# Expert units of one head by 128 tokens instead of four heads by 32 tokens, with the residual seeded into the sum banks

**Profile.** The page is one execution under the profiler, slowest core; times in us unless marked ns, Lnnn a source line. Parts: engine busy times, 40 slices in busy tenths (PEclk is TensorE's granted clock), DMA queues, the critical chain, the costliest instruction groups (busy, mean ns, idle before and its releaser), DMA issues.

```text
span 1826.5 us, 21618 instructions
## 1 busy us (share of the span) xinstructions
PE 1366.8 (75%) x7080; PEld 550.5 (30%) x7080; DVE 1169.7 (64%) x2705; ACT 597.3 (33%) x1530; POOL 551.0 (30%) x633
## 2 busy tenths in 40 slices
PE   8999999988874545698678865776787765655566
PEld 7856666653430010122122221221232210101011
DVE  5831334277776777656786647767877577677764
ACT  2421011124342323433443323433443333333332
POOL 2001232023332333322433224322342333333331
PEclk9999999999996676799777878897898977666677
DMA  9048697559999999999999999999999999999997
GB/s 358 5 176 345 204 373 263 230 211 419 420 420 419 417 415 417 420 417 409 417 392 418 416 418 406 419 417 416 384 410 418 420 421 421 421 422 418 418 421 292
DMA packets 118194, 681.29 MB, mean 373 GB/s; under 512 B 11790, under 2 KB 13970, under 8 KB 50114
## 3 DMA queue, kind: packets, MB, share of 16 engines
q0 software_dynamic: 78336, 553.68, 73.6%
q1 hardware_dynamic: 39745, 126.23, 18.0%
HBM read 678.30 MB, written 1.05 MB: 372 GB/s over the span
## 4 chain that ended last, share of the span: by engine, by line
DMA 37%; PE 29%; DVE 13%; ACT 4%; issue 3%; DVEq 3%; POOL 2%; ACTq 1%; POOLq 0%
DMA big<-in_peer_uv,expert 33%; PE ps L662 7%; DVE big L675 6%; PE ps L1900 6%; PE ps L1889 6%; PE ps L824 5%; DMA normed<-in_peer_uv,expert 5%; DVEq L528 2%; POOL big L634 2%; PE ps L647 2%; DVE residual L722 1%; ACT placed L706 1%; ACT L706 1%; ACT placed L710 1%; ACT L683 1%
## 5 line engine op out<-in xcount | busy, mean ns | idle before, releaser
L662 PE MATMUL ps<-big,placed 128*32 128x512 f32 x1992 | 596.1, 795 | 393.9 <-ACT placed L710 391.8
L675 DVE CUSTOM_DVE_ANT_0 big<-big,ps 128x1024 f32<-128x1024 f32 x498 | 595.7, 1219 | 340.4 <-DMA big<-in_peer_uv,expert 322.9
L634 POOL DMA_INDIRECT big<-in_peer_uv,expert x498 | 473.8, 951 | 1016.7 <-PE ps L662 855.9
L706 ACT ACTIVATE placed<-sel,dots 128x32 f32<-128x32 f32 x512 | 163.5, 319 | 797.2 <-DVE dots L675 789.6
L662 PEld LDWEIGHTS ps<-big,placed 128*32 128x32 f32 x1992 | 80.8, 122 | 820.5 <-ACT placed L710 734.7
L824 PE MATMUL ps<-big 128*128 128x512 f32 x384 | 187.2, 624 | 2.5 <-DVE big L1129 1.4
L710 ACT ACTIVATE placed<-placed,gate 128x32 f32<-128x32 f32 x512 | 164.6, 321 | 35.4 <-issue 0.3
L1900 PE MATMUL ps<-big,sc 128*128 128x512 f32 x256 | 115.5, 595 | 0.0
L1889 PE MATMUL ps<-ua,big 128*128 128x256 f32 (+1 forms) x512 | 110.4, 370 | 2.9 <-PEq L75 2.9
L824 PEld LDWEIGHTS ps<-big 128*128 128x128 f32 x384 | 69.8, 196 | 116.6 <-issue 108.7
L1889 PEld LDWEIGHTS ps<-ua,big 128*128 128x128 f32 x512 | 94.1, 194 | 27.8 <-issue 17.7
(11 more groups left out here) (371 smaller groups left out, 1280.2 us busy)
## 6 DMA issues: line engine op xcount, KB each, us to landing
big<-in_mlp_w SPq DMA_DIRECT2D x16, 2048.0 KB, 15.9
big<-in_peer_wq SPq DMA_DIRECT2D x2, 8192.0 KB, 26.9
big<-in_w_kv SPq DMA_DIRECT2D x32, 512.0 KB, 14.2
big<-in_peer_wq SPq DMA_DIRECT2D x32, 512.0 KB, 13.2
big<-in_w_in SPq DMA_DIRECT2D x5, 2048.0 KB, 17.8
big<-in_peer_uv,expert POOLq DMA_INDIRECT x530, 15.0
big<-in_w_q SPq DMA_DIRECT2D x16, 512.0 KB, 14.0
big<-in_w_o SPq DMA_DIRECT2D x16, 512.0 KB, 10.3
```

The costliest lines, as they stand in the source:

```text
L634: nc.gpsimd.indirect_dma_start(out=pair_row(n), out_offset=None, in_=rows, in_offset=bass.IndirectOffsetOnAxis(ap=expert[:, n // TOPK % DE ...
L662: last = nc.tensor.matmul(acc[r:r + TOK, :], placed[:, n % RING, :], pair_row(n)[:, D + BANK * half:D + BANK * (half + 1)], start=(opens a ...
L675: nc.vector.tensor_tensor_reduce(out=row, in0=row, in1=rows_x, scale=1.0, scalar=0.0, op0=ALU.mult, op1=ALU.add, accum_out=dots[:, u % 2, ...
L706: a.activation(to, sel32[:], ACT.Gelu, scale=dots[:, u % 2, k:k + 1])
```

**Timings so far.**

- time, median of 3 runs: 1830.41 us (1829.29 to 1832.8)
- span of the profiled execution: 1826.5 us
- PE (TensorE matmul) busy: 1366.8 us, 75%
- DVE (VectorE) busy: 1169.7 us, 64%
- ACT (ScalarE) busy: 597.3 us, 33%
- POOL (GpSimd) busy: 551.0 us, 30%
- gathers, share of the 16 DMA engines' time: 73.6%, 553.68 MB
- chain that ended last: DMA 37%, PE 29%, DVE 13%

**Task.**

```python
PEER_HEADS = 8
PEER_N_KEYS = 128
PEER_TOPK = 16
...
        s = jnp.einsum('bthpc,hpnc->bthpn', q, sub_keys,
                       preferred_element_type=jnp.float32)
        top_s, top_i = lax.top_k(s, PEER_TOPK)
        ...
        best_s, best_pos = lax.top_k(cand_s, PEER_TOPK)
        expert = jnp.take_along_axis(cand_i, best_pos, axis=-1)
        gate = jax.nn.softmax(best_s, axis=-1)
        u_sel = jnp.take(u, expert, axis=0)
        v_sel = jnp.take(v, expert, axis=0)
        act = jax.nn.gelu(jnp.einsum('btd,bthkd->bthk', hx, u_sel,
                                     preferred_element_type=jnp.float32), approximate=False)
        return jnp.einsum('bthk,bthkd->btd', (gate * act).astype(h.dtype), v_sel)
```

**Change tried.** A unit becomes one head by 128 tokens. Its queries, scores and slots then use all 128 columns of TensorE's weights; the slot's matrix is 128x128, made from the identity. The rows of the tokens are built once for a tile, by transposes. The two halves of a row of sums have a bank each (0 and 1) for the whole tile; TensorE first multiplies the residual by the identity into them, every slot adds to them, and at the end of the tile ScalarE copies both banks back to the residual. The output is stored by halves of its columns instead of by 32 rows. The queries, the scores of both layers and the waits are adapted to the new order.

```diff
@@ -99,8 +99,7 @@
         lam8 = sb("minus_8_softplus", [P, NC])
         att_m = sb("att_m", [P, 2 * ATT_H])
         att_s = sb("att_s", [P, 2 * ATT_H])
-        placed = sb("placed", [P, RING, 32])
-        sel32 = sb("sel32", [P, 32])
+        placed = sb("placed", [P, RING, P])
         sel16 = sb("sel16", [P, META])
         head_sums = sb("head_sums", [P, 24])
         ratio = sb("ratio", [P, POOL_GROUPS, META])
...
@@ -282,7 +281,7 @@
 
         def tile_units(layer, t):
 
-            return [(layer, t, g, half) for g in range(QUADS) for half in range(2)]
+            return [(layer, t, head) for head in range(PH)]
 
         UNITS = tile_units(0, 0) + tile_units(0, 1) + tile_units(1, 0) + tile_units(1, 1)
         L0_UNITS = 16
@@ -294,17 +293,17 @@
 
             return META + P * t
 
-        def opens_group(u):
-
-            return u == 0 or UNITS[u][:3] != UNITS[u - 1][:3]
-
-        def closes_group(u):
-
-            return u + 1 == len(UNITS) or opens_group(u + 1)
-
-        def group_of(u):
-
-            return sum(opens_group(i) for i in range(u + 1)) - 1
+        def opens_tile(u):
+
+            return u % PH == 0
+
+        def closes_tile(u):
+
+            return u % PH == PH - 1
+
+        def sums_out(engine, tiles):
+
+            engine.wait_ge(S("tile_out"), 2 * tiles)
 
         def slots_done(engine, name, n):
 
@@ -337,17 +336,15 @@
 
         def queries_pe(pe, u):
 
-            _, t, g, half = UNITS[u]
-            at = first_column(t) + TOK * g
+            _, t, head = UNITS[u]
+            at = first_column(t)
             if u >= 2:
                 pe.wait_ge(S("q_rows_out"), u - 1)
             for k in range(KD):
                 if u == 0 and k % 4 == 0:
                     pe.wait_ge(S("ffn0_t_out"), k // 4 + 1)
-                for j in range(QUADS):
-                    cols = D * half + 256 * j
-                    last = nc.tensor.matmul(bank(4 + u % 2)[TOK * j:TOK * (j + 1), 0:256], hnt[:, k, at:at + TOK],
-                                            wq_peer[:, k, cols:cols + 256], start=(k == 0), stop=(k == KD - 1))
+                last = nc.tensor.matmul(bank(4 + u % 2)[:, 0:256], hnt[:, k, at:at + P],
+                                        wq_peer[:, k, 256 * head:256 * (head + 1)], start=(k == 0), stop=(k == KD - 1))
             last.then_inc(S("q_rows_done"), 1)
 
         def queries_act(act, u):
@@ -375,15 +372,13 @@
 
         def scores0_pe(pe, u):
 
-            half = UNITS[u][3]
+            head = UNITS[u][2]
             pe.wait_ge(S("q_out"), u + 1)
             if u >= 1:
                 pe.wait_ge(S("ffn0_scores_out"), u)
-            for j in range(QUADS):
-                for p in range(2):
-                    last = nc.tensor.matmul(bank(7)[TOK * j:TOK * (j + 1), P * p:P * (p + 1)],
-                                            q_cols[u % 2][:, P * p + TOK * j:P * p + TOK * (j + 1)],
-                                            keys_t0[:, 2 * (QUADS * half + j) + p, :], start=True, stop=True)
+            for p in range(2):
+                last = nc.tensor.matmul(bank(7)[:, P * p:P * (p + 1)], q_cols[u % 2][:, P * p:P * (p + 1)],
+                                        keys_t0[:, 2 * head + p, :], start=True, stop=True)
             last.then_inc(S("ffn0_scores_done"), 1)
 
         def scores0_act(act, u):
@@ -405,10 +400,7 @@
             other_tile()
             queries_pe(pe, 1)
             pe.wait_ge(S("h1"), 4)
-            for half in range(2):
-                last = nc.tensor.matmul(bank(2 + half), select[:], ffn0_rows[:, BANK * half:BANK * (half + 1)],
-                                        start=True, stop=True)
-            last.then_inc(S("rows_ready"), 1)
+            unit_rows(pe, 0)
             query_columns_pe(pe, 1)
             scores0_pe(pe, 1)
             ffn0_transposes(pe, 1)
@@ -461,8 +453,8 @@
             if u < L0_UNITS:
                 dve.wait_ge(S("ffn0_scores_out"), u + 1)
             else:
-                _, t, _, half = UNITS[u]
-                dve.wait_ge(S("f_scores_out"), 2 * t + half + 1)
+                _, t, head = UNITS[u]
+                dve.wait_ge(S("f_scores_out"), 2 * t + head // QUADS + 1)
 
         HALF = TOPK // 2
 
@@ -638,36 +630,37 @@
 
         def unit_rows(pe, u):
 
-            _, t, g, _ = UNITS[u]
-            at = first_column(t) + TOK * g
-            slots_done(pe, "dots_done", TOPK * u)
+            at = first_column(UNITS[u][1])
+            if u:
+                slots_done(pe, "dots_done", TOPK * u)
             for k in range(KD):
-                to = bank(2 + k // 4)[:, P * (k % 4):P * (k % 4 + 1)]
-                for j in range(QUADS):
-                    last = nc.tensor.matmul(to[TOK * j:TOK * (j + 1), :], hnt[:, k, at:at + TOK], ident[:],
-                                            start=True, stop=True)
+                last = nc.tensor.transpose(bank(2 + k // 4)[:, P * (k % 4):P * (k % 4 + 1)], hnt[:, k, at:at + P], ident[:])
             last.then_inc(S("rows_ready"), 1)
 
         def slot_value(pe, n):
 
             u, k = n // TOPK, n % TOPK
-            group = group_of(u)
-            acc = bank(group % 2)
-            opens, closes = opens_group(u), closes_group(u)
-            if k == 0 and opens and group >= 2:
-                pe.wait_ge(S("tile_out"), group - 1)
+            first, final = opens_tile(u) and k == 0, closes_tile(u) and k == TOPK - 1
+            if first:
+                layer, t, _ = UNITS[u]
+                if u:
+                    sums_out(pe, u // PH)
+                if layer == 0:
+                    pe.wait_ge(S("h1"), 2 * (t + 1))
+                else:
+                    pe.wait_ge(S("f_h3"), t + 1)
+                for half in range(2):
+                    nc.tensor.matmul(bank(half), ident[:], h[:, t, BANK * half:BANK * (half + 1)], start=True, stop=False)
             slots_done(pe, "weights_ready", n + 1)
             for half in range(2):
-                r = 2 * TOK * (k % 2) + TOK * half
-                last = nc.tensor.matmul(acc[r:r + TOK, :], placed[:, n % RING, :],
-                                        pair_row(n)[:, D + BANK * half:D + BANK * (half + 1)],
-                                        start=(opens and k < 2), stop=(closes and k >= TOPK - 2))
+                last = nc.tensor.matmul(bank(half), placed[:, n % RING, :],
+                                        pair_row(n)[:, D + BANK * half:D + BANK * (half + 1)], start=False, stop=final)
             last.then_inc(S(f"v_used{UNITS[u][0]}"), 1)
 
         def dots_of(dve, u, ks):
 
-            if ks[0] == 0 and opens_group(u):
-                dve.wait_ge(S("rows_ready"), group_of(u) + 1)
+            if ks[0] == 0 and opens_tile(u):
+                dve.wait_ge(S("rows_ready"), u // PH + 1)
             for k in ks:
                 n = TOPK * u + k
                 row = pair_row(n)[:, 0:D]
@@ -703,25 +696,18 @@
             slots_done(act, "dots_done", n + 1)
             if n >= RING:
                 slots_done(act, "v_used", n - RING + 1)
-            a.activation(to, sel32[:], ACT.Gelu, scale=dots[:, u % 2, k:k + 1])
+            a.activation(to, ident[:], ACT.Gelu, scale=dots[:, u % 2, k:k + 1])
             if k == 0:
                 act.wait_ge(S("gates_ready"), u + 1)
             act.drain()
             a.activation(to, to, ACT.Copy, scale=gate[:, u % DEEP, k:k + 1]).then_inc(S(f"weights_ready{UNITS[u][0]}"), 1)
 
-        def add_group(dve, u):
-
-            v = nc.vector
-            _, t, g, _ = UNITS[u]
-            group = group_of(u)
-            for par in range(2):
-                slots_done(dve, "v_used", TOPK * (u + 1) - 1 + par)
-                for half in range(2):
-                    r = 2 * TOK * par + TOK * half
-                    to = h[TOK * g:TOK * (g + 1), t, BANK * half:BANK * (half + 1)]
-                    last = v.tensor_tensor(to, to, bank(group % 2)[r:r + TOK, :], ALU.add)
-                dve.drain()
-            last.then_inc(S("tile_out"), 1)
+        def tile_sums(act, u):
+
+            t = UNITS[u][1]
+            slots_done(act, "v_used", TOPK * (u + 1))
+            for half in range(2):
+                step(act, nc.scalar.activation(h[:, t, BANK * half:BANK * (half + 1)], bank(half), ACT.Copy), "tile_out")
 
         def peer_vector(dve, other_tile):
 
@@ -739,19 +725,16 @@
             units = len(UNITS)
             for s in range(units):
                 for j in range(4):
-                    ahead = j == 0 and s > 0 and opens_group(s)
+                    ahead = j == 0 and s > 0 and opens_tile(s)
                     if ahead:
                         routes_at(dve, s, j)
                     dots_of(dve, s, range(4 * j, 4 * j + 4))
-                    if j == 1 and s >= 1 and closes_group(s - 1):
-                        add_group(dve, s - 1)
                     if not ahead:
                         routes_at(dve, s, j)
                     for t in range(NT):
```

(42 more changed lines are left out.)

**Outcome.** Run time went up by 1.3%.

| | before | after |
|---|---|---|
| median of 4 runs | 1830.8 us (1829.29 to 1832.8) | 1855.48 us (1850.15 to 1857.25) |
| ratio | | 1.0132, 95% interval 1.0115 to 1.0148 |
| span of the profiled execution | 1826.5 us | 1852.7 us |
| PE (TensorE) busy | 1366.8 us, 75% | 1670.6 us, 90% |
| DVE busy | 1169.7 us | 1126.9 us |

The account below looks back on a forecast made before the run. The prediction took the gathers of expert rows, 2.5 us a slot, to bound the kernel from about 400 us on. Late queries (+15 to +20), attention (+30), tile changes and tail were summed to +45 us: 1875 us, range 1843 to 1920.

Parts of the forecast that it names:

- The floor of the transfers: From about 400 us to the end, gathers of expert rows set the time, 2.5 us a slot; the change removes none.
- The slot's cost on TensorE: Every slot: four matmul records run one after the other, 1.8 us instead of 1.05, 385 us more over 512 slots.
- TensorE's clock: Where TensorE does little besides slots but is busier with them, its clock rises above 0.68 of the gathers-alone stretch.
- The late queries: First 14 steps of layer 0: queries and scores 4.4 us, slots 7.2, 11.6 against 10 us: +15 to +20 us.
- The attention stretch: 800 to 1500 us: TensorE's work fills 87 to 100 of each 100 us, costing 4 to 5%, +30 us.
- What the change gives back: TensorE saves some 35 us on one line, about 15 on layer 0's scores; VectorE's 43.7 us of additions are off-path.
- The sum: Whole kernel: late queries, attention, tile changes and tail together give +45 us.
- Tile changes and tail: At tile changes a few us more, partly hidden; at the kernel's end a change of about 1 us.
- The way to the other side: Gathers: 15 us transfers let the ring hide every overrun, clock rises, fewer bubbles save 3 us: 1827 us; faster, chance 0.05.

**Why the prediction was right in direction and range and too high in size.**

**The main cause.** The changed kernel takes 24.7 us more because the matmul records of a slot no longer run side by side: a slot costs TensorE 1.72 us instead of 1.05 (or 0.54, where two slots stood ready). In two short stretches, the late queries of layer 0 and four steps of the attention, TensorE then needs longer than the transfers do. Putting only that cost into the kernel before, by sending both halves of every slot of a group to one range of columns, made it 33 us slower (ratio 1.0181). Taking TensorE's overrun out of the two stretches of the changed kernel, by spreading the late queries and leaving out seven eighths of the meta tokens' K and V products, left 2 us (1831.78 against 1829.87 us, a ratio of 1.0011 instead of 1.0132).

**The floor of the transfers.** The prediction took the gathers as what sets the time from 400 us on, at 2.5 us a slot, and the change as touching none of it. Right outside the two stretches: 553.68 MB before and after, and with the two overruns removed the changed kernel is within 0.2% of the old time, other order of rows or not.

**The slot's cost on TensorE.** Predicted: the records of the halves no longer overlap, 1.8 us for four. Right in mechanism, a little large: 16 records in 6.87 us, 0.43 each, 1.72 a slot. The price (0.45 us) was taken from eight records of the attention in 3.63 us and from 256 others in 115.5 us; in both groups a record starts 0.43 us after the one before it, and their times hold besides the end of the last record of a run, which takes 0.59 us by itself.

The prediction also had the old kernel's records run two at a time. That is so for a slot alone, four in 1.05 us (two pairs that start 0.43 us apart, and the end of the second). Where two slots stood ready, their halves went to four ranges of columns and all four ran side by side, eight records in 1.08 us (start us, us, what, from the old kernel's trace):

```profile
1227.33 1.08 PE ps L662 x8
```

The sum does not suffer from it, since both stretches were reckoned with the new price alone, but what the change took away is more than the 0.75 us a slot of the prediction: up to 1.18. That the loss of overlap is the point, not the width of the matrix, was shown by the old kernel with both halves sent to one column range: 16 records of 128x32 took 6.85 us. The Trainium skill says this in "TensorE: Matmul & The Clock Gate", Part 3: small results in distinct groups of 32 columns can run concurrently in one array. The old kernel's trace agrees, for two ranges at a time (four records in 1.05 us) and for four (eight in 1.08 us).

**TensorE's clock.** Predicted: more than the 0.68 of the stretch of gathers alone. Right: in 600 to 700 us TensorE went from 54 to 77% busy and the granted clock from 0.68 to 0.92; over 900 to 1500 us it went from 0.83 to 0.99. So the 351 us more that the slots' records are busy include a higher clock: each is dearer in work than the busy time tells. Behind idle time it can fall to the lower level: at the first tile change TensorE idled from 748.1 to 750.9 us, and then the granted clock of 752 to 754 us was 0.50, 1.2 instead of 2.4 GHz; the four records that seed the sums took 3.31 us, about twice the 1.72 us of four at the full clock. "TensorE: Matmul & The Clock Gate" of the Trainium skill, Part 1, has it that activity releases a throttle that is the default; the trace agrees, with a clock that rose with the load and was 0.50 behind the idle time.

**The late queries.** Predicted: 11.6 against 10 us a step, +15 to +20 us. The place was right, the size not: the step was 11.0 us (6.87 slots, 3.46 queries, 0.67 scores and transposes), and the kernel was 9.4 us further behind at slot 60 than at slot 0. Spreading the queries over twice the steps gave back 11 to 13 us. The 0.6 us too much a step came from prices too high by 5 to 7%, and the old kernel's steps took 10.2 us and not 10, so that the overrun was 0.8 us and not 1.6; where two nearly equal sums are subtracted, such errors double or halve the answer.

**The attention stretch.** This step failed. Predicted: TensorE's load of 87 to 100% from 800 to 1500 us costs 4 to 5% of the whole 700 us, +30 us. Measured: 11 us, nearly all of it in four steps between 815 and 893 us, and none from 900 to 1500 us, where TensorE was busy for 92%, clock 0.99, and the DMA engines as full as before (414 and 412 GB/s). Two things were missing in that step. A load under 100% was turned into a loss, but TensorE's queue has only to deliver a buffer before the transfers under way run out, and those took a median of 13.5 us from issue to landing. And the weights of the attention lengthen the transfers of the same steps: an ordinary product costs TensorE 1.72 us (L810) and brings 512 KB with it, about 1.25 us at 420 GB/s, so that a step of four slots and four products is 13.8 us against 15. Only with the meta tokens' part (0.98 us per product, no byte more) does TensorE's sum pass that of the transfers, 17.7 against 15. With seven eighths of that part left out, the stretch lost nothing. So the second reason is shown by a run; the first is a reading of these figures, and no run varied the number of buffers.

**What the change gives back.** Predicted: some 35 us of TensorE's work on the rows of the tokens, 15 on layer 0's scores, and VectorE's additions, which are off the path. TensorE was busy for 4.1 instead of 43.6 us with these rows and for 9.9 instead of 21.6 us with these scores. How much of that is in the time was not measured by itself; the old kernel with the dearer slots, which keeps this work, lost 33 us and the changed one 24.7.

**The sum.** Its terms (+15 to +20, +30, a few us, 1 us) come to 48 us or more, and not to the +45 that it gives; and 14 steps with an overrun of 1.6 us each would be 22 us, not 15 to 20. Both large terms were too high, the attention's by a factor of nearly three. The direction and the first of the two places came from the mechanism; that the time fell inside 1843 to 1920 us owes much to the width of that range.

**Tile changes and tail.** Predicted: a few us for four tile changes and about 1 us for the tail. TensorE waited 14.7 us in all for ScalarE's copy of the sums:

```profile
PE ps L653 <- ACT residual L710: 14.7, 3, 8.8
```

but against the old kernel slot 144, behind the first change, was no later than slot 128 at it (12.1 and 12.4 us); across the other two changes the lag grew by 2.6 and 3.1 us, which is within the scatter of single slots. From ScalarE's start on the last slot to the end it is 7.4 instead of 5.9 us. The 1.7 us at the first slot are scatter: in the traces of the three kernels made from the changed one it began 2.6 us later and 0.1 and 1.0 us earlier than in the old one. The 2 us that remain with both overruns removed are thus of the size of the longer tail (1.5 us) and what the tile changes cost; how they divide stays open.

**The way to the other side.** The prediction named it, with 1827 us: the ring hides every overrun. It hides the first ones: from slot 0 to slot 16 the changed kernel fell back by only 1.0 us. From there to slot 60 it fell back by 8.4 us, 0.8 a step, and eight buffers can't hide a lag that only grows.

**What to carry to other kernels.**

Where an engine feeds back into a saturated ring of transfers, compare its work with the transfers step by step: a step costs only what the engine's sum has over that of the bytes which the same step moves, and a mean load of 92% can cost nothing. Before widening a matmul from 32 to 128 columns, see whether narrow ones run side by side today; the wide form costs no more only if it takes as many fewer records as ran side by side before. The slots kept their number of records and lost; the queries went from 64 records in 3.59 us to 16 in 3.46. And if one stretch overruns, the first thing to try is to move independent work out of it: here the queries at every second step took nearly half of the loss away (the ratio fell from 1.0132 to 1.0072) with all work still done.

**What the runs showed of the hardware that I had not expected.**

The width of the stationary matrix did not matter at all once the records ran one by one: 16 records of 128x32 took 6.85 us and 16 of 128x128 took 6.87 us. Float32 records of 128x32 in four ranges of columns ran four at a time without a visible price: eight in 1.08 us, where four in two ranges took 1.05. And a slot by itself at full clock took 1.88 us from its first record to the end of its last instead of 1.05, 79% more, which raised TensorE's busy time in a stretch of gathers alone by only 42% (54.10 to 76.60 us from 600 to 700 us), since the granted clock rose from 0.68 to 0.92.
